# A limit of five gathers under way, indices read in place, and GpSimd's gather loop written out

### Which function is being tuned?

```python
best_v, best_j = lax.top_k(cand_v, PEER_TOPK)
ids = jnp.take_along_axis(cand_id, best_j, axis=-1)   # 8 heads x 16 = 128 experts per token
gates = jax.nn.softmax(best_v, axis=-1)

def block(args):                                      # 128 tokens
    xb, ib, gb = args
    ub = jnp.take(u_tab, ib, axis=0)                  # table: 16384 x 1024, float32
    a = jnp.einsum('td,ted->te', xb, ub)
    w = gb * jax.nn.gelu(a, approximate=False)
    vb = jnp.take(v_tab, ib, axis=0)
    return jnp.einsum('te,ted->td', w, vb)
```

### What does the change do?

GpSimd waits, before each gather, until the gather five places before it has landed, so at most five are under way. The copies of the indices go: a gather reads its column of `ids` itself. The loop over pieces is written out, so all waits are for constants. The order of the gathers and the waits for free buffers stay, and so do the other engines' programs. VectorE's top-k stays in whole steps between the groups.

```diff
-        idu = small[:, 160:176].bitcast(U32).rearrange("p (b s) -> p b s", b=2)
-        idv = small[:, 176:192].bitcast(U32).rearrange("p (b s) -> p b s", b=2)
...
-            def stage_ids(dst, n):
-                wait_alone(pool)
-                chain.link(pool.tensor_copy(dst, ids[:, bass.ds(n * GROUP, GROUP)] if not isinstance(n, int)
-                                            else ids[:, n * GROUP:(n + 1) * GROUP]))
-
-            def u_rows(n, s, b, first=False):
-                if not first:
+            def u_rows(n, s, first=False):
+                if first:
+                    if s >= 5:
+                        pool.wait_ge(u_landed[s - 5], 16)
+                else:
+                    landed_back(v_landed, (n - 1) * GROUP + s - 3)
                     pool.wait_ge(u_free, (n - 1) * GROUP + s + 1)
-                gather(urow[:, s, :], peer_u[0], idu[:, b, s:s + 1], u_landed[s])
-
-            def v_rows(n, s, b, first=False):
-                if not first:
+                i = n * GROUP + s
+                gather(urow[:, s, :], peer_u[0], ids[:, i:i + 1], u_landed[s])
+
+            def landed_back(landed, back):
+
+                if back >= 0:
+                    pool.wait_ge(landed[back % GROUP], 16 * (back // GROUP + 1))
+
+            def v_rows(n, s):
+                if n + 1 < NG:
+                    landed_back(u_landed, (n + 1) * GROUP + s - 2)
+                if n > 0:
                     pool.wait_ge(v_free, (n - 1) * GROUP + s + 1)
-                gather(vgat[:, s, :], peer_v[0], idv[:, b, s:s + 1], v_landed[s])
...
+                elif s % (GROUP // 2) == 0:
+                    await_full(pool, ("pq", 2 + s // (GROUP // 2), 1))
+                i = n * GROUP + s
+                gather(vgat[:, s, :], peer_v[0], ids[:, i:i + 1], v_landed[s])
+
+            def piece(k):
+
+                for n in range(k * GPP, (k + 1) * GPP):
+                    ahead = n + 1
+                    if ahead < NG and ahead % GPP == 0:
+                        pool.wait_ge(ids_ready, ahead // GPP + 1)
                     for s in range(GROUP):
-                        if more:
-                            u_rows(n + b + 1, s, (b + 1) % 2)
-                        if first and b == 0 and s % (GROUP // 2) == 0:
-                            await_full(pool, ("pq", 2 + s // (GROUP // 2), 1))
-                        v_rows(n + b, s, b % 2, first and b == 0)
+                        if ahead < NG:
+                            u_rows(ahead, s)
+                        v_rows(n, s)
...
-            stage_ids(idu[:, 0, :], 0)
...
-            piece(0, 0, first=True)
-            with pool.Fori(1, PIECES - 1) as k:
-                chain.loop(k - 1, 2 * GPP)
-                piece(k * GPP, k)
-                chain.end_loop(PIECES - 2)
-            piece(NG - GPP, PIECES - 1, last=True)
+            for k in range(PIECES):
+                piece(k)
```

More of the change, by code:

```diff
@@ L724, in v_rows @@
-            def v_rows(n, s, b, first=False):
-                if not first:
-                    pool.wait_ge(v_free, (n - 1) * GROUP + s + 1)
-                gather(vgat[:, s, :], peer_v[0], idv[:, b, s:s + 1], v_landed[s])
-            def piece(n, k, first=False, last=False):
-                for b in range(GPP):
-                    more = not (last and b == GPP - 1)
-                    if more:
[L734 to L737, removed]
-                    for s in range(GROUP):
-                        if more:
-                            u_rows(n + b + 1, s, (b + 1) % 2)
-                        if first and b == 0 and s % (GROUP // 2) == 0:
-                            await_full(pool, ("pq", 2 + s // (GROUP // 2), 1))
-                        v_rows(n + b, s, b % 2, first and b == 0)
+            def u_rows(n, s, first=False):
[4 more added lines that the diff above has]
+                    landed_back(v_landed, (n - 1) * GROUP + s - 3)
+                    pool.wait_ge(u_free, (n - 1) * GROUP + s + 1)
+                i = n * GROUP + s
+                gather(urow[:, s, :], peer_u[0], ids[:, i:i + 1], u_landed[s])
@@ L772, in _ @@
                     await_full(pool, ("pq", 1, 1))
-                u_rows(0, s, 0, first=True)
-            piece(0, 0, first=True)
-            with pool.Fori(1, PIECES - 1) as k:
-                chain.loop(k - 1, 2 * GPP)
-                piece(k * GPP, k)
-                chain.end_loop(PIECES - 2)
-            piece(NG - GPP, PIECES - 1, last=True)
+                u_rows(0, s, first=True)
+            for k in range(PIECES):
+                piece(k)
             inverse_rms(5, (ss[:, 1:2], rstd[:, 1:2], D))
```

### What does the profiler show before the change?

The page is one execution under the profiler, slowest core; times in us unless marked ns, Lnnn a source line. Parts: engine busy times, 40 slices in busy tenths (PEclk is TensorE's granted clock), DMA queues, the critical chain, the costliest instruction groups (busy, mean ns, idle before and its releaser), DMA issues.

```text
span 1261.4 us, 11906 instructions
## 1 busy us (share of the span) xinstructions
PE 1045.5 (83%) x3339; PEld 534.0 (42%) x3339; DVE 642.4 (51%) x1463; ACT 271.6 (22%) x741; POOL 547.2 (43%) x653
## 2 busy tenths in 40 slices
PE   2899999899777777777877777777779999999988
PEld 2767764785222222222322222222226545574553
DVE  3633664466766567476666775674441152202430
ACT  3003231103111102020113221111012433115230
POOL 1300000146777777777777777777760002000000
PEclk9999999999999999999999999999999988999999
DMA  9994751659999999999999999999998344033300
GB/s 345 309 326 145 256 200 59 224 218 364 397 400 394 392 399 386 400 393 394 399 394 390 376 398 396 397 399 393 407 376 307 133 156 138 1 108 133 133 0 33
DMA packets 121589, 361.66 MB, mean 287 GB/s; under 512 B 13416, under 2 KB 16240, under 8 KB 121424
## 3 DMA queue, kind: packets, MB, share of 16 engines
q0 software_dynamic: 76000, 276.39, 56.8%
q1 hardware_dynamic: 42768, 82.97, 18.4%
q10 hardware_dynamic: 2784, 1.88, 0.5%
HBM read 360.15 MB, written 1.05 MB: 286 GB/s over the span
## 4 chain that ended last, share of the span: by engine, by line
PE 40%; POOL 17%; issue 16%; DMA 14%; ACT 6%; DVE 5%; POOLq 1%; ACTq 0%; DVEq 0%
POOL wring L712 17%; PE bank L1140 14%; PE bank L1150 8%; DMA wring<-in_peer_v,small 7%; DMA wring<-in_peer_u,small 6%; PE bank L1331 4%; PE bank L1131 4%; PE bank L1197 2%; DVE wring L1809 2%; PE bank L1211 1%; DVE R L1572 1%; DMA xrow<-in_x 1%; PE bank L1234 1%; PE bank L1485 1%; PE bank L1484 1%
## 5 line engine op out<-in xcount | busy, mean ns | idle before, releaser
L1331 PE MATMUL bank<-wring,hT 128*128 128x512 f32 x1024 | 500.8, 615 | 155.8 <-DMA wring<-in_peer_v,small 147.2
L1809 DVE CUSTOM_DVE_ANT_0 wring<-wring,bank 128x1024 f32<-128x1024 f32 x256 | 307.0, 1219 | 209.1 <-DMA wring<-in_peer_u,small 208.9
L1331 PEld LDWEIGHTS bank<-wring,hT 128*128 128x128 f32 x1024 | 175.1, 189 | 481.1 <-issue 433.9
L712 POOL DMA_INDIRECT wring<-in_peer_u,small x256 | 245.4, 959 | 96.4 <-issue 67.1
L712 POOL DMA_INDIRECT wring<-in_peer_v,small x256 | 241.7, 944 | 82.8 <-issue 57.8
L1140 PE MATMUL bank<-wring,hT 128*128 128x512 f32 (+1 forms) x448 | 196.6, 597 | 0.0
L750 POOL TENSOR_SCALAR small<-small 128x2 f32<-128x2 f32 (+3 forms) x16 | 3.1, 193 | 380.6 <-ACTq L822 219.6
L1140 PEld LDWEIGHTS bank<-wring,hT 128*128 128x128 f32 x448 | 85.5, 193 | 103.0 <-issue 103.0
L928 ACT ACTIVATE small<-small 128x8 f32<-128x8 f32 x32 | 6.7, 209 | 497.4 <-DVE small L1809 497.4
L1150 PE MATMUL bank<-hT,wring 128*128 128x256 f32 x448 | 101.0, 386 | 0.9 <-DVE hT L1589 0.9
L1150 PEld LDWEIGHTS bank<-hT,wring 128*128 128x128 f32 x448 | 85.5, 193 | 15.1 <-issue 3.6
(11 more groups left out here) (251 smaller groups left out, 882.3 us busy)
## 6 DMA issues: line engine op xcount, KB each, us to landing
wring<-in_w_in SPq DMA_DIRECT2D x14, 2048.0 KB, 9.2
wring<-in_ada_w SPq DMA_DIRECT2D x8, 2048.0 KB, 11.7
wring<-in_w_out SPq DMA_DIRECT2D x6, 2048.0 KB, 11.2
wring<-in_ada_w SPq DMA_DIRECT2D x8, 1024.0 KB, 16.2
wring<-in_peer_wq SPq DMA_DIRECT2D x4, 2048.0 KB, 12.0
wring<-in_peer_u,small POOLq DMA_INDIRECT x256, 6.1
wring<-in_peer_v,small POOLq DMA_INDIRECT x256, 6.1
wring<-in_w_in SPq DMA_DIRECT2D x2, 1792.0 KB, 14.2
```

The costliest lines, as they stand in the source:

```text
L712: pool.indirect_dma_start(dst, None, table, bass.IndirectOffsetOnAxis(index, 0)).then_inc(landed, 16)
L1331: last = pe.matmul(pb[half][:, :], diag[:, b * GROUP + s, :], vgat[:, s, half * 512:(half + 1) * 512], start=False, stop=False, skip_group ...
L1809: dve.tensor_tensor_reduce(urow[:, s, :], urow[:, s, :], h_psum(t), 1.0, 0.0, ALU.mult, ALU.add, a8[:, b, s:s + 1]).then_inc(u_free, 1)
```

### How fast was the old version?

| | |
|---|---|
| time, median of 3 runs | 1265.68 us (1262.97 to 1265.86) |
| the profiled execution's own time | 1263.19 us |
| its span in the trace | 1261.4 us |
| TensorE busy | 1045.5 us (83%) |
| VectorE busy | 642.4 us (51%) |
| GpSimd busy | 547.2 us (43%) |
| ScalarE busy | 271.6 us (22%) |
| moved by DMA | 361.66 MB, 276.39 MB of it by the gathers |

### What happened to the run time?

Change in run time: +1.7%.

The changed kernel takes 1283.09 us (median of 10 runs, 1273.23 to 1285.17), the kernel before 1258.52 us (10 runs, 1254.65 to 1265.86): a ratio of 1.0169 with a 95% interval of 1.0135 to 1.0204. It is slower by 1.7%, and the forecast was faster.

What follows compares the result with a forecast made beforehand. The prediction took the transfers, at 1.28 us a gather, to bound the gather stage: 643 us in place of 670, 27 less, minus some 7 us for gaps, so 1265.7 - 20 = 1246 us, range 1232 to 1266.

Steps and rivals of the forecast that it cites:

- the index copies gone: Gather stage on GpSimd: staging indices adds 1.14 us between groups, 32 times, about 36 us; not all comes back.
- the transfers then the bound: Gather stage: transfers keep 1.28 us per gather, so 502 gathers take 643 us in place of 670.
- 7 us for gaps: Gather stage: some 7 us taken off the gain where waits for a landing or free buffer leave transfers a gap.
- 27 less 7: Gather stage: 27 us gained at the transfers' pace, less some 7 us for gaps, a net gain of 20 us.
- The written-out loop at nothing: GpSimd's program: the written-out loop priced at nothing; slower fetching of the longer program would eat part of the gain.
- The limit: GpSimd before each gather: wait nearly always armed, five under way allow 5.5 us to land; a satisfied wait costs nothing.
- queueing that the limit itself would remove: Gather landings: the difference between the median of 6.1 us and the allowed 5.5 us was taken for removable queueing.
- 0.88 was assumed: GpSimd: after a wait it needs 0.88 us to start a gather.
- The side that the forecast called the strongest against it: Gather stage: landings stay at 6.1 us, 1.40 us per gather, stage 703 us, kernel about 1298 us; slower given 0.16.

### Why was the prediction wrong?

The forecast was 1246 us: the index copies gone (about 36 us of pauses on GpSimd), the transfers then the bound at 1.28 us a gather, and only some 7 us for gaps that waits would leave. Measured were 1283.09 us, 1.0169 times the kernel before. The main cause is the limit of five gathers under way. With the limit taken out and the rest of the change kept, the kernel took 1239.31 us, and the stage from the first gather to the last landing 670 us in place of 705 (691 before the change).

**The copies and the pace of the transfers: right.** With the loop written out alone the stage took 691 us, as before; with the copies gone as well and no limit, 670. So the copies were worth 21 us, and the forecast had 27 less 7 for gaps. From the first v gather to the last it expected 643 + 7 = 650 us; without the limit these took 650.8, 1.296 us each. So the 7 us for gaps were about right where there is no limit. The pace of the landings is the same in all these kernels: the median distance of two landings of a kind (u or v) is 2.56 to 2.57 us in all but the kernel with copies and limit (2.59). What differs is how often it is missed: one distance in ten is longer than 2.57 us without a limit, than 3.01 before, than 3.21 in the changed kernel.

**The written-out loop at nothing: right by itself.** Alone it measured 0.9981 (0.9934 to 1.0029).

**The limit: the step that failed.** The forecast reckoned that five under way at 1.28 us a gather allow 6.4 - 0.9 = 5.5 us from issue to landing, saw a median of 6.1 us, took the difference for queueing that the limit itself would remove, and so left the limit no price but its share of the 7 us for gaps. The limit removed 0.4 us and no more: the median is 5.7 us in the changed kernel. A gather that is held starts 0.82 us behind the landing (0.88 was assumed, from a gather behind a copy). So by the medians a gather follows every (5.73 + 0.82) / 5 = 1.31 us; by the means, which count late landings and stalls too, (5.81 + 1.03) / 5 = 1.37. Measured were 1.36 us a gather, 682.5 us from the first v gather to the last: 32 us more than the 650.8 without the limit, where the forecast had 7 us for gaps of every kind.

The lost time shows on GpSimd. About 300 of 512 gathers started 0.82 us behind the landing five back, with some 37 us of idle time before them in all, and four stalls of 2.4 us, one every 98 gathers, add 9.7; such stalls stand in every kernel with a limit and in none without. All its idle time beyond 0.30 us a gather is some 55 us, against some 27 without the limit. On average 4.2 gathers were under way with the limit, 4.5 before (at times up to 7) and 8.2 without it; the stage's bytes went at 382, 390 and 402 GB/s. That a late landing leaves a gap because too little is queued behind it is my reading of these numbers. What speaks for it is a pause of GpSimd of 10 us in the kernel without the limit: with a dozen gathers under way the landings stayed at most 1.68 us apart. The side that the forecast called the strongest against it (landings stay at 6.1 us, 1.40 us a gather, about 1298 us) was near in its mechanism and too high in its size.

What a wait for a landing means the Trainium skill tells, "DMA: Bandwidth & Descriptors", in "Why a DMA increments its semaphore by 16 and not by 1": a DMA is spread over up to 16 engines that finish independently, and only the full count means that all has landed. The trace of the changed kernel agrees: the 16 increments of one gather lie 1.3 us apart in the median, from the first to the last. A limit on landed gathers thus waits for the slowest engine; that the others run dry meanwhile is argued from this, not shown.

**The sum of the parts.** Stages by the traces, one of each kernel: 691 before; 691 with the loop written out; 670 with the copies gone too; 705 with the limit on top. With the limit and the copies together it was 747, so the limit costs 56 us beside the copies and 35 without them, and the removal of the copies hid a part of its price. With six under way the stage took 675 us: for the stage five is just too few here, and six is nearly enough. The whole kernel with six took 1254.02 us, still 15 more than without a limit.

**What stays open.** The medians lie 24.6 us apart, the stage only 14 to 20 (705 and 711 us in two traces of the changed kernel). In the traces the time behind the gathers goes with the clock granted to TensorE there: 299 us at 0.99 and 317 us at 0.92 for one and the same changed kernel, 306 us at 0.96 for the kernel before. Whether the changed kernel meets the low clock more often than the kernel before, and why, was not settled. The clock's mean over a whole run does not tell: of the changed kernel one run took 1271.06 us at 0.989 and another 1283.48 us at 0.988. Nor was it shown what the stalls every 98 gathers wait for; only that they come with the limit, and at the same four gathers however many instructions of GpSimd lie between them.

### What carries over to other kernels?

Ahead of a cap on transfers under way, work out what it allows: the number under way times the pace of the landings, less the time from a landing to the next start. Here, with 0.82 us for that start, five allow 5.6 us from issue to landing and six 6.9, and the trace before, with 4.5 under way on average, had a median of 6.1. Above the one, below the other: five cost the stage 35 us, six cost it 5. Latency that looks like queueing should not be counted on to go away under the cap. The time to land in a trace with many more under way is no measure for this, since it holds the queue as well (11.4 us here with 8 under way on average).

A pause of the issuing engine costs little while enough transfers are queued behind it, and here at least its full length where a cap kept them from being queued. So cap and pauses are not to be priced separately: the pauses for the index copies, some 36 us in all, cost 21 us without the cap and 42 with it.

### What did the runs show of the hardware?

- A gather whose wait was met early starts 0.30 us behind the end of the one before it, one that was held by a wait 0.82 us behind the landing, 0.5 us more.
- The busy share of the DMA engines stood at 0.97 to 1.02 in this stage in all kernels, while they moved from 361 to 402 GB/s; a share near 1 did not mean that there was nothing to gain.
- TensorE's clock fell to 1.2 GHz, half of 2.4, for stretches behind the gathers. In the slower trace of the changed kernel one of them lasted 17.1 us; the windows ahead of it and of it show the engine busy for 12.25 of 13.30 us and then all the time, at half the clock:

```profile
1072.00:1085.30 13.30, 12.25 (x54) 7.02 (x52) 4.06 (x6) 6.29 (x16) 6.00 (x10) 1.00 0.35 100
1085.30:1102.40 17.10, 17.10 (x53) 11.65 (x53) 4.67 (x20) 3.94 (x16) 0.47 (x1) 0.50 0.33 92
```
